# Down weights of the expert sweep issued by ScalarE in its own DMA queue, up weights by the sync engine

## The chip, the cores and the metric

The kernel runs on one core of a Trainium2 chip, in one launch. The metric is the device time of that launch in microseconds; lower is better. A core has TensorE for matrix products, VectorE, ScalarE and GpSimd for the rest, a sync engine that only waits and issues transfers, and 16 DMA engines which move the data of every queue.

## What is computed

A trunk of two layers over 512 tokens of width 1024, all in float32. Layer 0 mixes with a diagonal state-space head group beside a gated linear recurrence, layer 1 with latent attention. The change touches neither. After each mixer stands a mixture of 64 experts, of which each token takes two:

```python
def hierarchical_moe(h, w_group, b_group, w_expert, b_expert, w1, w3, w2):
    ...
    def expert_block(args):
        xb, e = args
        return (jax.nn.silu(xb @ w1[e]) * (xb @ w3[e])) @ w2[e]

    y_disp = lax.map(expert_block, (x_disp.reshape(n_blocks, MOE_BLOCK, dm), blk_expert))
    ...
```

`w1` and `w3` (1024 x 256 each) are the up weights, `w2` (256 x 1024) the down weights: 1 MiB each, so 3 MiB an expert and 192 MiB a layer, read once from HBM.

## The kernel before

**The sweep.** Each layer's experts are computed in one sweep of 19 passes (`NP`), q = 0 to 18. A pass holds two or four experts, each on its own strip of TensorE's rows; `ORDER` gives the passes' blocks: 2, 2 and 4 experts, and then four times a round of 2, 4, 4, 4. An expert's place in this order is its turn t, 0 to 63; `PASS_AT[t]` is its pass. Turns 0 to 5 are fixed experts, loaded before the sweep (`STATIC` = 6). From turn 6 on the expert's number is only known after the routing; it stands in `elist`, and an engine must load it into a register before it can issue the transfer.

Pass 1 holds turns 2 and 3, pass 2 turns 4 to 7, pass 3 turns 8 and 9, pass 4 turns 10 to 13, pass 14 turns 46 to 49, pass 15 turns 50 and 51, pass 16 turns 52 to 55, pass 17 turns 56 to 59, pass 18 turns 60 to 63.

**A pass on TensorE** (`moe_tensor`): the up products of the pass (L1687, `te_up`), the combine products of the pass before (L1724), the transposes of the next pass's token rows (L1672), the transposes of the hidden activations (L1696), the down products (L1713, `te_down`). ScalarE applies the gate function to the up products (L1777, `gate`), copies half of the next pass's rows (L1771, `rows`), and then half of the down products (L1784, `yout`); VectorE does the product of the gate (L1813), the eight additions of the pass before (L1802) and the other halves of the copies. The token rows come in by indirect transfers of GpSimd (L1652).

**The buffers.** Up weights lie in seven slots, four in `ring`, one each in `wbuf`, `extra` and `region_a`; down weights in six (`SLOTS`), four in `ring` and two in `wbuf`. So turn t's up weights may be loaded when the up products of the turn that had its slot before are done (`s_up`, `up_before(t)`, mostly t - 7), and its down weights when the down products of turn t - 6 are done (`s_dn`).

**What sets the order of the transfers.** The sync engine issues all weights, in a list written out in `moe_sync`. It is one engine: when it waits, everything behind it in the list waits too. For each pass it loads the numbers of its experts (L1904), then issues their up weights (L1876, two transfers an expert) each behind its wait, then their down weights (L1881), each behind a wait for pass `PASS_AT[t - 6]`. In the last pass the down weights come in halves (L1886). The waits of TensorE on the weights are in `te_up` (s_w13) and `te_down` (s_w2).

ScalarE issues transfers in a queue of its own too, but before the change none in the sweep: only the stores of the normed rows to `hrow` ahead of it (L2172, four of 512 KB, in runs of 4 KB a partition) and the output at the end.

Of the kernel before, what the change touches and what calls it, by code (L numbers as in the profile page):

```python
# [28 lines left out]
NE = NG * EG  # L29
# [5 lines left out]
STATIC = 6  # L35
# [12 lines left out]
def strips(block):  # L48

    if block < 2:  # L50
        return [(64 * g, 64, 2 * block + g) for g in range(2)]
    if block < 6:
        return [(64 * g, 64, 2 * block + 2 + g) for g in range(2)]
    if block == 6:
        return [(32 * g, 32, r) for g, r in enumerate((4, 5, 14, 15))]
    return [(32 * g, 32, 4 * block - 12 + g) for g in range(4)]
# [3 lines left out]
NP = len(ORDER)  # L60
NBLK = NP
TIMES = [(p, r) for p, b in enumerate(ORDER) for _, _, r in strips(b)]
WHEN = {r: t for t, (p, r) in enumerate(TIMES)}
PASS_AT = [p for p, r in TIMES]
# [33 lines left out]
def hybrid_decoder(nc, a, out):  # L98
    ctx = ExitStack()
    with ctx:  # L100
        def sb(name, shape, dt=F32):
            return ctx.enter_context(nc.sbuf_tensor(name, shape, dt))

        def sem(name):
            return ctx.enter_context(nc.semaphore(name))
# [13 lines left out]
        elist = sb("elist", [1, NE], I32)  # L119
# [63 lines left out]
        V, S, G, TE = nc.vector, nc.scalar, nc.gpsimd, nc.tensor  # L183
# [1170 lines left out]
        w2 = [ring[b][:, 2, :] for b in range(RING)] + [wbuf[:, 4096:6144], wbuf[:, 6144:8192]]  # L1354
        SLOTS = len(w2)
# [14 lines left out]
        def up_before(t):  # L1370

            return max(u for u in range(t) if UP_SLOT[u] == UP_SLOT[t])
# [14 lines left out]
        s_ec, s_er, s_el = sem("s_ec"), sem("s_er"), sem("s_el")  # L1387
# [5 lines left out]
        s_dn, s_ye = sem("s_dn"), sem("s_ye")  # L1393
# [4 lines left out]
        s_ow = [sem(f"s_ow{l}") for l in range(2)]  # L1398
# [3 lines left out]
        s_w2 = [sem(f"s_w2{b}") for b in range(SLOTS)]  # L1402
# [358 lines left out]
        def moe_scalar(l):  # L1761
            def rows(n):
                if n % NP == 0:
                    S.wait_ge(s_xtp, 2 * n + 1)
                    if n:
                        S.wait_ge(s_up, n)
                    S.activation(xtr[:, 0:4, :].rearrange("p k s -> p (k s)"), ps[:, 0, :], ACT.Copy).then_inc(s_xte, 1)
                S.wait_ge(s_xtp, 2 * n + 2)
                if n:
                    S.wait_ge(s_up, n)  # L1770
                S.activation(xtr[:, 4:8, :].rearrange("p k s -> p (k s)"), ps[:, 1, :], ACT.Copy).then_inc(s_xte, 1)  # L1771

            def gate(n):
                S.wait_ge(s_up, n + 1)
                if n:
                    S.wait_ge(s_ht, n)
                S.activation(hid, ps[:, 2, 0:DE], ACT.Silu).then_inc(s_si, 1)  # L1777

            def yout(n):
                S.wait_ge(s_dn, 2 * n + 2)  # L1780
                if n:
                    S.wait_ge(s_cb, 8 * n)
                last = n % NP == NP - 1
                S.activation(yo[:, 512:1024], ps[:, 7, :], ACT.Copy).then_inc(s_yl[l][1] if last else s_ye, 1)  # L1784

            rows(NP * l)
            for q in range(NP):
                n = NP * l + q
                gate(n)
                if 0 < q < NP - 1:  # L1790
                    rows(n + 1)
                yout(n)
                if q == 0:
                    rows(n + 1)
                if q == NP - 2:
                    extra_scalar(l, overflow(S, l))

# [77 lines left out]
                src = a[name][w][bass.ds(e, 1), :, :].rearrange("a (p k) f -> p (a k f)", k=KC)  # L1875
                nc.sync.dma_start(w13[b][:, n, :], src).then_inc(s, 16)  # L1876

        def down_weights_load(b, w, e, s):

            src = a["moe_w2"][w][bass.ds(e, 1), :, :].rearrange("a (p k) f -> p (a k f)", k=FC)  # L1880
            nc.sync.dma_start(w2[b], src).then_inc(s, 16)  # L1881

        def down_half_load(b, w, e, nh, s):

# [4 lines left out]
            up_weights_load(UP_SLOT[e], l, e, s_w13[UP_SLOT[e]])  # L1889

        def down_load(l, e):
            down_weights_load(e % SLOTS, l, e, s_w2[e % SLOTS])

        def moe_sync(l):

            SP = nc.sync
            SP.wait_ge(s_el, l + 1)
            for q in range(NP):
                n = NP * l + q
                todo = []  # L1900
                for t in range(STATIC, NE):
                    if PASS_AT[t] == q:
                        r = TIMES[t][1]
                        e = SP.value_load(elist[0:1, r:r + 1], min_val=0, max_val=NE - 1)  # L1904
                        todo.append((t, e))
                for t, e in todo:
                    if t == 6:
                        SP.wait_ge(s_fr, 2 * l + 2)
                        SP.wait_ge(s_hst, 64 * l + 64)
                    else:  # L1910
                        SP.wait_ge(s_up, NP * l + PASS_AT[up_before(t)] + 1)
                    up_weights_load(UP_SLOT[t], l, e, s_w13[UP_SLOT[t]])
                if q < NP - 1:
                    for t, e in todo:
                        SP.wait_ge(s_dn, 2 * (NP * l + PASS_AT[t - SLOTS]) + 2)
                        down_weights_load(t % SLOTS, l, e, s_w2[t % SLOTS])
                else:
                    SP.wait_ge(s_dn, 2 * (n - 1))
                    for nh in range(2):
                        for i, (t, e) in enumerate(todo):  # L1920
                            if i == 2 and nh == 0:
                                SP.wait_ge(s_dn, 2 * n)
                            down_half_load(t % SLOTS, l, e, nh, s_wl[l][nh])
# [6 lines left out]
        def overflow(eng, l):  # L1930
            eng.wait_ge(s_ov, l + 1)
            return eng.value_load(ovi[0:1, 32:33], min_val=0, max_val=OVPAIR)
# [61 lines left out]
        def extra_scalar(l, nov):  # L1994
            st = s_ostep[l]

            def body(i):
                S.wait_ge(st, STEPS * i + OUP)
                S.activation(xhid, ps[0:XR, 2, 0:DE], ACT.Silu).then_inc(st, 1)
            extra_blocks(S, l, nov, body)  # L2000
# [41 lines left out]
        def extra_sync(l):  # L2042
            SP = nc.sync
            nov = overflow(SP, l)
            with SP.If(0 < nov):
                SP.wait_ge(s_dn, 2 * (NP * l + NP - 2) + 2)
                SP.dma_start(h, hrow[l].rearrange("(c p) d -> p c d", p=P)).then_inc(s_hb[l], 16)
                with SP.Fori(0, OVPAIR) as i:
                    with SP.If(i < nov):
                        for g in range(2):  # L2050
                            e = SP.value_load(ovi[0:1, bass.ds(2 * i + g, 1)], min_val=0, max_val=NE - 1)
                            up_weights_load(2 + g, l, e, s_ow[l])
                            down_weights_load(4 + g, l, e, s_ow[l])
                        SP.wait_ge(s_ostep[l], STEPS * (i + 1))
                        SP.sem_inc(s_gate, 1)

# [6 lines left out]
        def _(sp):  # L2063
# [19 lines left out]
            for e in range(4):  # L2083
                down_load(0, e)
# [181 lines left out]
```

## Time and profile before

| | before |
|---|---|
| time, median of 3 runs | 1466.14 us (1465.83 to 1468.42) |
| the profiled execution | 1466.75 us |
| its span, first to last instruction | 1464.9 us |
| TensorE busy | 1244.7 us (85%) |
| ScalarE busy | 258.9 us (18%) |
| moved by DMA | 447.32 MB, mean 305 GB/s |
| chain of work: TensorE, DMA | 51%, 35% |
| first sweep, up products of pass 0 to the last combine | 244.9 to 720.6 us |
| second sweep | 983.1 to 1459.8 us |

The span is one profiled execution; a wait belongs to the engine that stood still, and is put down to what came last. The chain of work is followed back from the last instruction. Issues of the sync engine and of ScalarE are not counted as busy time; the time from an issue to its landing is listed apart from it. The sweeps are together some 65% of the span.

### The profile page before, as it was taken

What the parts mean: (1) busy time and instruction counts of PE and PEld (TensorE: products, weight loads), DVE (VectorE), ACT (ScalarE), POOL (GpSimd) and SP (SyncE); (2) the same over time, 40 slices, a digit from 0 to 9 for tenths busy, and PEclk for the clock granted to TensorE, in tenths of its full rate; (3) what the DMA queues carried; (4) which work ended last, traced back from release to release, by engine and by line L of the source; (5) the groups of instructions that cost most, each with busy time, mean ns of one, the idle gap of its engine ahead of it and who ended that gap; (6) DMA issues with size and microseconds to landing.
All of it is one profiled execution on the core that took longest, in us unless ns stands there. A gap on an engine that the chain in (4) does not pass through costs nothing.

```text
span 1464.9 us, 16933 instructions
## 1 busy us (share of the span) xinstructions
PE 1244.7 (85%) x6452; PEld 574.2 (39%) x6452; DVE 622.4 (42%) x1221; ACT 258.9 (18%) x521; POOL 79.5 (5%) x81
## 2 busy tenths in 40 slices
PE   6989999997786786877999999998996876877777
PEld 5556445333232232322464566453332232322232
DVE  7999126534242242232415684265432232232233
ACT  5245121000000000000336653120000000000000
POOL 2013001000000000000000000001000000000000
PEclk9999999999898898888999999999998998988899
DMA  6100937899999999999610206267999999999996
GB/s 229 57 1 31 380 124 298 336 420 420 420 420 420 421 420 420 420 407 398 250 47 11 108 23 266 108 233 296 422 419 420 420 421 421 419 420 420 416 398 238
DMA packets 78019, 447.32 MB, mean 305 GB/s; under 512 B 10607, under 2 KB 12799, under 8 KB 29424
## 3 DMA queue, kind: packets, MB, share of 16 engines
q1 hardware_dynamic: 69536, 428.54, 71.9%
q0 software_dynamic: 6384, 11.32, 2.2%
q10 hardware_dynamic: 2016, 6.34, 1.1%
q8 instruction: 54, 0.88, 0.2%
q14 instruction: 29, 0.24, 0.0%
HBM read 450.54 MB, written 6.29 MB: 312 GB/s over the span
## 4 chain that ended last, share of the span: by engine, by line
PE 51%; DMA 35%; DVE 7%; SPq 4%; issue 2%; ACT 1%; DVEq 0%; POOLq 0%; ACTq 0%
DMA ring<-in_moe_w 20%; PE ps L1687 18%; DMA region_a<-in_moe_w 12%; PE ps L1724 4%; PE ps L1047 4%; SPq L1876 3%; PE ps L939 3%; PE ps L1713 2%; PE ps L959 2%; PE ps L370 2%; PE ps L963 2%; PE ps L486 2%; PE ps L446 2%; PE ps L1033 1%; PE ps L1004 1%
## 5 line engine op out<-in xcount | busy, mean ns | idle before, releaser
L1687 PE MATMUL ps<-ring,region_b 128*32 128x512 f32 (+1 forms) x1216 | 311.7, 672 | 95.6 <-DMA ring<-in_moe_w 56.7
L1724 PE MATMUL ps<-region_b 128*128 128x512 f32 x576 | 256.8, 599 | 1.4 <-ACT region_b L1784 1.4
L1802 DVE TENSOR_TENSOR x<-ps,x 128x512 f32<-128x512 f32 x288 | 199.1, 691 | 53.5 <-PE ps L1724 49.9
L1813 DVE TENSOR_TENSOR scr<-scr,ps 128x256 f32<-128x256 f32 x38 | 16.0, 421 | 470.4 <-ACT scr L1777 470.4
L1687 PE MATMUL ps<-wbuf,region_b 128*32 128x512 f32 x288 | 154.6, 699 | 62.9 <-DMA ring<-in_moe_w 62.9
L1687 PEld LDWEIGHTS ps<-ring,region_b 128*32 128x32 f32 (+1 forms) x1216 | 82.3, 130 | 252.2 <-issue 249.6
L1724 PEld LDWEIGHTS ps<-region_b 128*128 128x128 f32 x576 | 106.5, 190 | 152.0 <-issue 148.8
L1687 PE MATMUL ps<-extra,region_b 128*32 128x512 f32 x288 | 154.6, 699 | 0.0
L1713 PE MATMUL ps<-ring,scr 128*32 128x512 f32 (+1 forms) x704 | 130.9, 596 | 15.0 <-DVE scr L1819 15.0
L1687 PE MATMUL ps<-region_a,region_b 128*32 128x512 f32 x256 | 140.5, 712 | 0.0
L1777 ACT ACTIVATE scr<-ps 128x256 f32<-128x256 f32 x38 | 14.6, 383 | 460.1 <-PE ps L1687 460.1
L1687 PEld LDWEIGHTS ps<-wbuf,region_b 128*32 128x32 f32 x288 | 34.6, 126 | 123.8 <-issue 123.8
L1713 PE MATMUL ps<-wbuf,scr 128*32 128x512 f32 (+1 forms) x320 | 72.6, 596 | 7.1 <-DVE scr L1819 7.1
L1771 ACT ACTIVATE region_b<-ps 128x512 f32<-128x512 f32 x38 | 22.7, 597 | 262.2 <-PE ps L1672 262.2
L1826 DVE COPY region_b<-ps 128x512 f32<-128x512 f32 x38 | 26.3, 691 | 77.2 <-PE ps L1713 77.2
L1713 PEld LDWEIGHTS ps<-ring,scr 128*32 128x32 f32 (+1 forms) x704 | 33.3, 116 | 65.8 <-issue 45.3
L370 PE MATMUL ps<-region_b,wbuf 128*128 128x512 f32 x128 | 55.8, 594 | 0.0
L1784 ACT ACTIVATE region_b<-ps 128x512 f32<-128x512 f32 x38 | 22.7, 597 | 155.0 <-PE ps L1713 155.0
L494 DVE TENSOR_TENSOR x<-ps,x 128x512 f32<-128x512 f32 x16 | 10.9, 690 | 77.3 <-PE ps L486 44.5
L1652 POOL DMA_INDIRECT scr<-hrow,blkidx x18 | 18.1, 1004 | 440.3 <-PE ps L1672 355.7
L1652 POOL DMA_INDIRECT region_b<-hrow,blkidx x18 | 18.0, 1000 | 340.1 <-PE ps L1672 339.5
L370 PEld LDWEIGHTS ps<-region_b,wbuf 128*128 128x128 f32 x128 | 24.1, 190 | 30.1 <-issue 29.9
(328 smaller groups left out, 1581.4 us busy)
## 6 DMA issues: line engine op xcount, KB each, us to landing
ring<-in_moe_w SPq DMA_DIRECT2D x232, 1024.0 KB, 21.3
wbuf<-in_moe_w SPq DMA_DIRECT2D x76, 1024.0 KB, 19.3
extra<-in_moe_w SPq DMA_DIRECT2D x36, 1024.0 KB, 21.5
region_a<-in_moe_w SPq DMA_DIRECT2D x32, 1024.0 KB, 23.6
ring<-in_moe_w SPq DMA_DIRECT2D x16, 512.0 KB, 10.3
wbuf<-in_ev_w_in SPq DMA_DIRECT2D x3, 2048.0 KB, 14.8
wbuf<-in_ev_w_out SPq DMA_DIRECT2D x2, 2048.0 KB, 14.5
hrow<-region_a ACTq DMA_DIRECT2D x8, 512.0 KB, 10.4
```

Source lines behind the costliest of these rows:

```text
L370: last = TE.matmul(ps[:, bank, :], w[:, k, m * P:(m + 1) * P], hT[:, k, :], start=k == 0, stop=k == KC - 1)
L446: TE.matmul(ps[:, 4 + (n + 2) % 4, :], gT[:, k, (n // 2) * P:(n // 2 + 1) * P], wout0[n % 2][:, MT + k, :], start=k == 0, stop=False)
L486: last = TE.matmul(ps[:, 4 + (n + 2) % 4, :], ya[:, k, (n // 2) * P:(n // 2 + 1) * P], wout0[n % 2][:, k, :], start=False, stop=k == MT - 1)
L939: last = TE.matmul(ps[:, UBANK[2 * c + n], 0:HW], hT[:, k, c * P:(c + 1) * P], win[n][:, k, :], start=k == 0, stop=k == KC - 1)
L959: last = TE.matmul(bank, cT[:, k, cc], wuq[:, k, n * 512:(n + 1) * 512], start=k == 0, stop=k == 2)
L1047: last = TE.matmul(ps[:, n, :], oT[:, k, (n // 2) * P:(n // 2 + 1) * P], wout[n % 2][:, k, :], start=k == 0, stop=k == KC - 1)
L1652: G.indirect_dma_start(xin[q % 2], None, hrow[l], bass.IndirectOffsetOnAxis(ap=blkidx[:, b:b + 1], axis=0), bounds_check=T - 1, oob_is_err ...
L1687: last = TE.matmul(ps[r, 2, :], xtr[:, k, r], up_weights(UP_SLOT[t], k), start=k == 0, stop=k == KC - 1)
L1713: last = TE.matmul(ps[r, 6 + nh, :], hidT[:, f, r], w2[t % SLOTS][:, at:at + 512], start=f == 0, stop=f == FC - 1)
L1724: TE.matmul(ps[:, SUMS[i % 4], :], back[:, i // 2, :], yo[:, (i % 2) * 512:(i % 2 + 1) * 512], start=True, stop=True).then_inc(s_cb, 1)
L1802: V.tensor_tensor(xs, ps[:, SUMS[i % 4], :], xs, ALU.add).then_inc(s_ca, 1)
L1876: nc.sync.dma_start(w13[b][:, n, :], src).then_inc(s, 16)
```

## The change

Turns 6 to 59's down weights leave the sync engine's list. ScalarE issues them instead, in a new step `next_down(q)` behind its copy of the down products of pass q: for each turn t whose slot pass q has freed it loads the number of the expert and issues the transfer. It needs no wait for that, as the copy has waited for the same down products. In pass 0 the step comes behind the copy of pass 1's rows as well, and behind a new wait for the expert list. The down weights of the last pass stay with the sync engine, in halves, and so do turns 0 to 5.

```diff
+            def next_down(q):
+                for t in range(STATIC, NE):
+                    if PASS_AT[t - SLOTS] == q and PASS_AT[t] < NP - 1:
+                        r = TIMES[t][1]
+                        e = S.value_load(elist[0:1, r:r + 1], min_val=0, max_val=NE - 1)
+                        down_weights_load(S, t % SLOTS, l, e, s_w2[t % SLOTS])
+
             rows(NP * l)
             for q in range(NP):
                 n = NP * l + q
...
                 yout(n)
                 if q == 0:
                     rows(n + 1)
+                    S.wait_ge(s_el, l + 1)
+                next_down(q)
                 if q == NP - 2:
                     extra_scalar(l, overflow(S, l))
...
-        def down_weights_load(b, w, e, s):
+        def down_weights_load(eng, b, w, e, s):
 
             src = a["moe_w2"][w][bass.ds(e, 1), :, :].rearrange("a (p k) f -> p (a k f)", k=FC)
-            nc.sync.dma_start(w2[b], src).then_inc(s, 16)
+            eng.dma_start(w2[b], src).then_inc(s, 16)
...
-                if q < NP - 1:
-                    for t, e in todo:
-                        SP.wait_ge(s_dn, 2 * (NP * l + PASS_AT[t - SLOTS]) + 2)
-                        down_weights_load(t % SLOTS, l, e, s_w2[t % SLOTS])
-                else:
+                if q == NP - 1:
```

The other calls of `down_weights_load` get `nc.sync` as their first argument and do what they did.

On the sync engine, at the sweep's start, before: turns 8 and 9's up weights (slots 1 and 2 of `ring`, two transfers each), then their down weights (`in_moe_w2`) behind pass 1, and after them the up weights of turn 10 (slot 3), each line behind the wait it shows:

```order
L1876 ISA [waits s_up]
L1876 DMA ring1<-in_moe_w1 128x2048
L1876 DMA ring1<-in_moe_w3 128x2048
L1876 ISA [waits s_up]
L1876 DMA ring2<-in_moe_w1 128x2048
L1876 DMA ring2<-in_moe_w3 128x2048
L1881 DMA ring2<-in_moe_w2 128x2048 [waits s_dn]
L1881 DMA ring3<-in_moe_w2 128x2048 [waits s_dn]
...
L1876 ISA [waits s_up]
L1876 DMA ring3<-in_moe_w1 128x2048
```

The same place now (line numbers are those of the changed file):

```order
L1885 ISA [waits s_up]
L1885 DMA ring1<-in_moe_w1 128x2048
L1885 DMA ring1<-in_moe_w3 128x2048
L1885 ISA [waits s_up]
L1885 DMA ring2<-in_moe_w1 128x2048
L1885 DMA ring2<-in_moe_w3 128x2048
...
L1885 ISA [waits s_up]
L1885 DMA ring3<-in_moe_w1 128x2048
```

Between turn 9's up weights and turn 10's, only the loads of four expert numbers are left.

On the sync engine, near the sweep's end, before: the last of pass 17's up weights (turn 59, slot 3 of `ring`), behind it turns 56 to 59's down weights, and then pass 18's first up weights (turn 60, `wbuf`):

```order
L1876 ISA [waits s_up]
L1876 DMA ring3<-in_moe_w1 128x2048
L1876 DMA ring3<-in_moe_w3 128x2048
L1881 DMA ring2<-in_moe_w2 128x2048 [waits s_dn]
L1881 DMA ring3<-in_moe_w2 128x2048 [waits s_dn]
L1881 DMA wbuf<-in_moe_w2 128x2048 [waits s_dn] x2
...
L1876 ISA [waits s_up]
L1876 DMA wbuf<-in_moe_w1 128x2048
```

There, too, the three lines of `in_moe_w2` are gone now, and the order of the up weights is the same. On ScalarE, in passes 1 and 2, before:

```order
L1777 ACTIVATE scr<-ps 128x256 [waits s_ht,s_up]
L1771 ACTIVATE region_b<-ps 128x512 [waits s_up,s_xtp]
L1784 ACTIVATE region_b<-ps 128x512 [waits s_cb,s_dn]
L1777 ACTIVATE scr<-ps 128x256 [waits s_ht,s_up]
```

and now, from pass 1's gate to pass 2's:

```order
L1777 ACTIVATE scr<-ps 128x256 [waits s_ht,s_up]
L1771 ACTIVATE region_b<-ps 128x512 [waits s_up,s_xtp]
L1784 ACTIVATE region_b<-ps 128x512 [waits s_cb,s_dn]
L1790 TENSOR_LOAD elist
L1790 ISA x2
L1890 ISA
L1890 DMA ring2<-in_moe_w2 128x2048
L1790 TENSOR_LOAD elist
L1790 ISA x2
L1890 ISA
L1890 DMA ring3<-in_moe_w2 128x2048
L1777 ACTIVATE scr<-ps 128x256 [waits s_ht,s_up]
```

Between the copy of the down products (L1784) and the next gate (L1777) there are now two loads of an expert's number with an issue behind each; in most passes there are four. Behind pass 15's copy the same two slots are filled, for turns 56 and 57.

## Rows read from the trace of the kernel before

**Rows 1.** The page: GB/s in 40 slices; the main queue (packets, MB, share).

```profile
GB/s 229 57 1 31 380 124 298 336 420 420 420 420 420 421 420 420 420 407 398 250 47 11 108 23 266 108 233 296 422 419 420 420 421 421 419 420 420 416 398 238
...
q1 hardware_dynamic: 69536, 428.54, 71.9%
```

**Rows 2.** Waits: who waited for what: us in total, times, longest us.

```profile
PE ps L1687 <- DMA ring<-in_moe_w: 119.7, 16, 12.5
...
SPq L1881 <- PE ps L1713: 204.9, 25, 11.4
```

**Rows 3.** Stretches: busy us (instructions) by engine, PEclk, DMA share, GB/s.

```profile
275.00:280.00 5.00, 4.41 (x24) 2.35 (x24) 2.74 (x5) 0.60 (x1) 1.00 (x1) 1.00 0.44 176
...
400.00:420.00 20.00, 14.82 (x56) 6.01 (x52) 8.02 (x13) 1.58 (x3) 1.00 (x1) 1.00 1.01 419
...
640.00:645.00 5.00, 4.89 (x24) 1.35 (x28) 0.00 (x0) 0.00 (x0) 0.00 (x0) 0.50 1.01 418
```

**Rows 4.** Timeline, sync engine, first sweep: start us, us, instruction.

```profile
260.52 9.85 SPq L1876 DMA_DIRECT2D ring<-in_moe_w  x4
281.82 0.81 SPq L1881 DMA_DIRECT2D ring<-in_moe_w  x2
285.49 0.82 SPq L1876 DMA_DIRECT2D ring<-in_moe_w  x2
```

**Rows 5.** DMA issues: KB, us to landing; issued at 288.99, then at 216.26 us.

```profile
wbuf<-in_moe_w SPq DMA_DIRECT2D x1, 1024.0 KB, 8.6
...
wbuf<-in_moe_w SPq DMA_DIRECT2D x1, 1024.0 KB, 5.1
```

**Rows 6.** The chain of work at the two sweeps' ends: start us, us, what.

```profile
640.11 9.86 PE ps L1687 x64
...
650.55 19.95 DMA ring<-in_moe_w
...
670.74 9.86 PE ps L1687 x64
...
689.38 3.69 PE ps L1713 x32
...
700.87 7.05 PE ps L1687 x64
...
1410.15 8.85 PE ps L1687 x64
...
1440.03 7.11 PE ps L1687 x64
```

**Rows 7.** Down-weight issues (L1881) from 612.4 us, then from 651 us.

```profile
L1881 SPq DMA_DIRECT2D ring<-in_moe_w x2: 2073/2076/2078, 618.3 to 620.5; - x2
...
DMA to landing us min/median/max: 29.2/29.7/32.1
...
DMA to landing us min/median/max: 21.9/22.9/23.9
```

**Rows 8.** Timeline of the sync engine near pass 16's end.

```profile
662.41 1.22 SPq L1881 DMA_DIRECT2D wbuf<-in_moe_w  x2
```

**Rows 9.** The sync engine's loads of expert numbers (L1904): ns min/median/max, start us.

```profile
L1904 SPq TENSOR_LOAD <-elist x116: 260/267/467, 245.0 to 1405.8; - x116
L1904 SPq FUSED_REGOPS  x116: 147/152/181, 245.5 to 1406.1; - x116
```

**Rows 10.** Timeline of ScalarE between pass 2's copy and pass 3's gate.

```profile
301.27 0.60 ACT L1784 ACTIVATE region_b<-ps 128x512 f32<-128x512 f32 x1 [3.90 <-PE ps L1713]
308.26 0.38 ACT L1777 ACTIVATE scr<-ps 128x256 f32<-128x256 f32 x1 [6.40 <-PE ps L1687]
```

**Rows 11.** Landing: down weights issued at 218.40, at 218.90; the four row stores (L2172).

```profile
wbuf<-in_moe_w SPq DMA_DIRECT2D x1, 1024.0 KB, 17.1
...
wbuf<-in_moe_w SPq DMA_DIRECT2D x1, 1024.0 KB, 20.4
...
DMA to landing us min/median/max: 9.8/13.8/15.5
```

More of the change, by code:

```diff
@@ L1891, in down_load @@
         def down_load(l, e):
-            down_weights_load(e % SLOTS, l, e, s_w2[e % SLOTS])
+            down_weights_load(nc.sync, e % SLOTS, l, e, s_w2[e % SLOTS])
         def moe_sync(l):
@@ L2052, in extra_sync @@
                             up_weights_load(2 + g, l, e, s_ow[l])
-                            down_weights_load(4 + g, l, e, s_ow[l])
+                            down_weights_load(nc.sync, 4 + g, l, e, s_ow[l])
                         SP.wait_ge(s_ostep[l], STEPS * (i + 1))
```

## The prediction

> **What bounds the kernel now.** I read the page first, for the two expert sweeps, then the waits, then stretches of a few microseconds, and last the chain of work at each sweep's end. On the page [rows 1] the transfer rate climbs to 420 GB/s in the eighth of 40 slices and stays there to the end of the sweep, in both layers, and nearly all of it goes through one queue, the sync engine's. In the waits [rows 2] TensorE's up products (L1687) wait 119.7 us, in 16 waits, for up weights in `ring`. The second row says that the sync engine stood 204.9 us in front of down-weight issues (L1881) waiting for down products (L1713). That looks like the prize, but it is none by itself: while it stood there, the DMA engines had work. In the stretch from 400 to 420 us [rows 3] their share is 1.01 at 419 GB/s, although TensorE is idle a quarter of the time. So the middle of a sweep is bound by bytes: 1 MiB takes 1.0486 MB / 420 GB/s = 2.5 us, one expert 7.5 us, a pass of four experts 30 us, against some 19.5 us of TensorE. An issue that comes earlier can gain only where the DMA engines are idle, or where it changes which bytes come first.
>
> They are idle at one place: right at a sweep's start. Between 275 and 280 us the share is 0.44 [rows 3]. The cause stands in the sync engine's issues [rows 4]: turn 9's up weights go out at 269.5 us (the end of the row of four that starts at 260.52), then turn 8's and 9's down weights only at 281.82, when pass 1's down products are done, and turn 10's up weights behind them at 285.49, although their slot came free with turn 9's.
>
> **Part 1, the start.** With the down weights gone from the sync engine's list, turn 8's up weights go out right behind turn 7's, and turn 10's at about 270.5 instead of 285.5. The amount released by 289 us is the same 14 MiB in both kernels; what differs is how much of it is still in the queue. Turn 11's first MiB is issued at 289 us and lands 8.6 us later, where one that finds an empty queue takes 5.1 us [rows 5]. So 3.5 us of backlog stood ahead of it; the second sweep starts in the same order, and I take the same. In the changed kernel the last thing ahead is turn 9's down weights, issued by ScalarE at about 283 to 284, and done at 283.8 + 5 = 288.8: the backlog is gone. **Gain: 2 x 3.5 = 7.0 us**, if the bytes stay the bound to the end.
>
> **Part 2, the order at the end.** The bytes cease to bound at pass 17 (turns 56 to 59). The chain [rows 6] shows turn 59's second half issued at 650.55, landing 19.95 us later at 670.50, and from 670.74 on TensorE without a pause: up products 9.86 us, its down products from 689.38, pass 18's up products from 700.87. So what counts is how many bytes go ahead of turn 59's up weights. Before, in one queue, turn 56's and 57's down weights are behind them: issued at 651.0 and 651.5, landed 21.9 and 23.9 us later [rows 7], so 2.4 and 4.9 us after. In the changed kernel ScalarE issues these two as soon as pass 15 is done, near 632, some 20 us earlier, and in a queue of their own. With equal turns of the two queues they have landed before 670. **Cost: 2 MiB, 5.0 us.** Turns 58 and 59 are released by pass 16's end and mostly don't get ahead. Net, turn 59's up weights land 5.0 - 3.5 = 1.5 us later, at 672.0.
>
> The same happens one pass earlier, more strongly: turn 55's up weights landed just before 640.11, and turns 52 to 55's down weights behind them, the last issued at 620.5 and landed over 29.2 us later [rows 7], near 650.0. All four go ahead now: +10.1 - 3.5 = +6.6 us, and with turns 56 and 57 fully ahead too +11.6. Pass 16 then starts at 646.7 to 651.7 instead of 640.1. From its start to the end of its down products went 22.3 us (to 662.4, where the sync engine issued the down weights that waited for them [rows 8]), so TensorE is ready for pass 17 at 669.0 to 674.0. Pass 17 starts with the later of this and 672.0: **at 672.2 to 674.0, middle 673.1, +2.4 us.**
>
> But it has then waited 3 us at the most, and before 8.3. The stretch at 640 to 645 us, after an idle stretch, was granted 0.50 [rows 3], the lower of the two levels (1.2 instead of 2.4 GHz), and such up products took 9.86 us against 7.1 where TensorE had been busy (the last row of [rows 6]). If the clock holds, pass 17's take 2.8 us less; in the second sweep (8.85 us, the row of 1410.15) 1.8. There pass 18 also waited 0.8 us for its up weights (1440.03 against 1410.15 + 8.85 + the 20.3 from 680.6 to 700.87), and those now go out before pass 16's end, not after. Sum of part 2 and 1: first sweep +2.4 - 2.8 = -0.4; second +2.4 - 1.8 - 0.8 = -0.2. **Together -0.6 us.** The rest of the sweep pays nothing: pass 17's down weights are due 18.7 us after its start.
>
> **Part 3, ScalarE.** It gains 54 issues in each sweep (turns 6 to 59), each with a load of the expert's number, which on the sync engine takes 0.27 + 0.15 us [rows 9], some 0.55 with the gaps between, and then 0.38 for the issue. Four are 0.8 + 4 x 1.0 = 4.8 us after pass 2's copy starts at 301.27; its next work, pass 3's gate, starts at 308.26 [rows 10], 7.0 us later. So they are hidden, by 2.2 us. In pass 0 they come behind the copy for pass 1's rows, so turn 6's and 7's down weights leave at about 263, some 5 us later; they are used in pass 2. The sync engine is freed of the same, which nobody waits for. ScalarE's new wait on s_el is long met (the sync engine's first load behind the same wait is at 245.0 [rows 9]). The price if the cover fails: in the full queue the sync engine's issues took 2.07 us [rows 7]; four of them on ScalarE make 0.8 + 4 x 2.6 = 11.2 us, the gate 4.2 us late, and behind it VectorE's product and its eight additions, for which TensorE's combine waits. I take 0, as ScalarE's queue never holds over 6 MiB; 4.2 us per sweep is the other end. Gathers of token rows get a smaller share beside two queues; they are issued a pass and more ahead.
>
> **How the queues share** is the one thing that the trace of before shows only aslant. While ScalarE's four row stores (issued from 224.3, landing 9.8 to 15.5 us later) ran beside turns 4 and 5's down weights, the latter landed at 235.5 and 239.3, 3.8 us apart instead of 2.5 [rows 11]: the sync engine kept two thirds, ScalarE's queue got one. Those stores have runs of 4 KB (1024 numbers a partition), the weights of 8 KB; taking one run in turn from each gives just that 2 to 1, and for two queues of weights 1 to 1. That is the value I take; 1 to 2 is kept as a bound. The Trainium skill (DMA: Bandwidth & Descriptors, Queues, rings and completion order) says that each engine goes round the queues that have work, packet by packet; by that rule, too, up and down weights get half each, and the row agrees with it. The same page (Issuing engines are not separate DMA queues) speaks against the change: transfers of several issuers interleave on the same 16 engines, and a second issuer saves only issuing time. Taken alone it would make the time of this change 0 but for the start's hole; the middle stretches agree with it.
>
> **Rivals.** *Faster, the order costs nothing:* the two down weights don't get ahead of turn 59's, since pass 15 and its release slip too, and only the start's gain is left: -7.0 us, and up to -4.6 more by the clock, -11.6; I take -8: 1458. For it: in the changed kernel pass 15 itself may be late. Against: 20 us of lead is much. *Slower, ScalarE's queue starves:* at one third each MiB of down weights takes 7.7 us. From 302 us (turn 10) 50 MiB to turn 59 are 385 us, to 687, and 15 gathers of half a MiB add 19: landed at about 708, where pass 17's down products began at 689.38. TensorE then waits for down weights, which is not among its waits now; it decides from a share under about 0.34 (302 + 50 x 7.3 + 19 + 2 = 688). Price up to 19 a sweep, less what the up weights win with two thirds (the passes before run earlier, and release the down slots earlier); I take 7: +14, 1480. *Slower, ScalarE late:* issues stall as above, 4.2 us in each sweep: +8.4, 1474.5. *The rate changes:* two queues of the same runs could move by 1% either way, of 2 x 380 us: 7.6. *It does nothing*, as the page's rule has it: 1466.1, inside the forecast's own case, with which it shares its chance.
>
> **The numbers.** The profiled execution took 1466.75 us with a span of 1464.9; -0.6 gives 1466.15; the median of the runs shown is 0.6 below that execution, so 1465.5. Since the unpriced terms (more sharing for gathers, later landing of the last part of a transfer) only cost, I say 1466.0. Chances: forecast 0.37, order free 0.24, starving 0.12, ScalarE late 0.16, rate 0.11 by halves. So faster by over 0.2% (2.9 us, about what the measurement can tell from nothing) 0.29; within 0.37; slower 0.34. The range leaves out the starving queue and the extreme of the gain: 1455 to 1477.
>
> **What would show it.** Share of the DMA engines at 275 to 285 and 1015 to 1025 us near 0.8 or more: part 1. Turn 59's up weights landing at about 672, pass 16 starting at 647 to 652, pass 17 with no long wait and up products near 7.1 us: part 2. ScalarE's gates right behind TensorE's up products in passes 3 to 5, and its issues near 0.4 us: part 3. TensorE waiting at L1713 for down weights would be the starving queue. Wrong it would be if the rate in the middle is not 420 GB/s, or if the last passes wait as long as before.

## The result: slower by 0.7%, just outside the range

| | before | after |
|---|---|---|
| time, median | 1466.43 us (1465.83 to 1468.42) | 1477.06 us (1476.63 to 1478.7) |
| ratio, 95% interval | | 1.0072 (1.0055 to 1.0090) |
| the profiled execution, its span | 1466.75, 1464.9 us | 1478.7, 1476.8 us |

The forecast was 1466.0 with 1455 to 1477, and the likeliest case was no change. The change costs 10.6 us.

**The middle is as forecast.** The page of after, with the transfer rate in 40 slices and its two queues of weights, against [rows 1]:

```profile
GB/s 227 57 1 34 401 124 299 305 411 420 421 419 421 421 416 420 418 406 375 243 38 20 103 27 275 95 249 315 400 420 421 420 420 420 419 410 410 420 377 217
...
q1 hardware_dynamic: 53984, 315.29, 52.7%
q10 hardware_dynamic: 17568, 119.59, 19.7%
```

The rate is again 420 GB/s, so two queues together (q1 is the sync engine's, q10 ScalarE's) are no faster and no slower than one. What is lower is the eighth and the ninth slice (305 and 411 instead of 336 and 420) and their like in the second layer (315 and 400 instead of 296 and 422, in a kernel that is 7 us late by then). That points at the sweep's start, which comes next.

**ScalarE is out of the matter.** Its timeline in after, between pass 2's copy and pass 3's gate, against [rows 10]:

```profile
306.85 0.60 ACT L1784 ACTIVATE region_b<-ps 128x512 f32<-128x512 f32 x1 [3.90 <-PE ps L1713]
307.81 1.40 ACTq L1890 DMA_DIRECT2D wbuf<-in_moe_w  x2
309.90 2.00 ACTq L1890 DMA_DIRECT2D ring<-in_moe_w  x2
313.85 0.38 ACT L1777 ACTIVATE scr<-ps 128x256 f32<-128x256 f32 x1 [6.40 <-PE ps L1687]
```

Four issues take 4.1 us and end 2 us ahead of the gate, which starts 7.0 us after the copy, as before. The other passes are alike: all 38 gates start 0.04 to 0.07 us behind the up products, in after and in before, and the closest issue ends 1.6 us ahead of its gate. The waits of after, against [rows 2]:

```profile
PE ps L1687 <- DMA ring<-in_moe_w: 126.8, 14, 18.8
...
PE ps L1687 <- DMA region_a<-in_moe_w: 39.1, 6, 9.1
...
PE ps L1672 <- DMA scr<-hrow,blkidx: 10.7, 2, 5.8
...
SPq L1885 <- PE ps L1687: 674.6, 36, 28.8
```

The sync engine's stand in front of down products is gone, and another has taken its place, in front of up products. No wait of L1713 for a transfer is there. But the third row is one that my argument never mentions: TensorE waits twice, once in each sweep, for token rows, 5.8 and 4.9 us.

**The sweep's start.** The same stretch in the two kernels: TensorE at pass 1's transposes and up products, first before and then after:

```profile
260.41 1.16 PE L1672 MATMUL ps<-con,scr 128*128 128x128 f32 x8 [2.06 <-DMA scr<-hrow,blkidx]
262.26 7.09 PE L1687 MATMUL ps<-ring,region_b 128*64 128x512 f32 x32 [0.69 <-ACT region_b L1771]
```

```profile
263.45 1.97 PE L1672 MATMUL ps<-con,scr 128*128 128x128 f32 x8 [5.75 <-DMA scr<-hrow,blkidx]
266.11 8.83 PE L1687 MATMUL ps<-ring,region_b 128*64 128x512 f32 x32 [0.69 <-ACT region_b L1771]
```

The wait for the rows was there before, 2.06 us long, and is 5.75 us now. The landing of that gather (L1652, issued at 254.6 us by GpSimd), the transfer alone:

```profile
scr<-hrow,blkidx POOLq DMA_INDIRECT x1, 8.9
```

Before, it was issued at 255.21 and landed 5.16 us later. Turn 8's up weights stood behind turn 6's and 7's down weights then, at 260.52 [rows 4]. Now nothing holds them, the sync engine issues them at 253.63 and 254.07, 0.9 and 0.5 us ahead of the gather, and the gather shares the engines with 2 MiB more. The stretches of after that answer to [rows 3]:

```profile
265.00:270.00 5.00, 4.31 (x12) 1.21 (x13) 4.17 (x16) 0.60 (x1) 0.99 (x1) 0.54 0.52 172
275.00:280.00 5.00, 5.00 (x12) 2.25 (x13) 3.73 (x6) 0.37 (x1) 0.00 (x0) 1.00 0.79 282
285.00:290.00 5.00, 5.00 (x40) 1.49 (x40) 4.23 (x5) 0.60 (x1) 0.00 (x0) 1.00 0.66 228
400.00:420.00 20.00, 19.41 (x93) 7.71 (x92) 8.47 (x14) 1.58 (x3) 1.00 (x1) 1.00 1.01 418
```

The idle stretch at 275 us is mostly filled (0.79, before 0.44), as part 1 wanted. But with pass 1 late, its slots come free late, and new idle stretches stand at 265 (0.52, before 1.01) and 285 us (0.66, before 1.01).

**The sweep's end.** The chain of work of after, first sweep, against [rows 6]:

```profile
651.71 8.90 PE ps L1687 x64
...
661.20 17.11 DMA ring<-in_moe_w
678.31 0.24 issue
678.55 9.09 PE ps L1687 x64
...
696.41 3.69 PE ps L1713 x32
...
707.91 7.05 PE ps L1687 x64
```

Turn 59's second half lands at 678.31, before at 670.50. ScalarE's down weights of turns 56 and 57 left at 645.48 and 646.53 and landed 12.8 and 16.7 us later, ahead of it; before they landed 2.4 and 4.9 us behind it. The forecast had them leave near 632 us. Pass 15 ended at 644.8, 12.9 us later than before, so their lead over the issue of turn 59's second half (661.20) was 15 us and not 20, and that was still enough. The stretch in which pass 17 waits and starts:

```profile
675.00:680.00 5.00, 1.45 (x8) 0.46 (x12) 0.00 (x0) 0.00 (x0) 0.00 (x0) 0.58 1.01 423
```

TensorE is idle for two thirds of it, and the granted clock is near the lower level.

**The account.** Starts of the up products in the profiles, in us, give two stretches of a sweep: pass 0 to pass 2, and pass 2 to pass 18. Each cell has the first sweep and the second.

| kernel | pass 0 to 1 | pass 0 to 2 | pass 2 to 18 |
|---|---|---|---|
| before | 17.4, 17.9 | 36.8, 38.9 | 419.1, 418.1 |
| after | 21.9, 21.0 | 43.1, 42.0 | 420.5, 420.4 |

My theory before any experiment: the rows of pass 1 (about +4 a sweep) and the order at the end (+5) cost, the filled idle stretch gives (-3.5) and the clock gives nothing back. The rivals: a ScalarE that delays its own work; a second queue that costs in itself; a loss that is made wholly at one end.

### The profile page after: what moved, and what is told of

Read it like the earlier page. It is cut to its first block, busy times and chain, and to the rows that moved or that the text cites. A ratio compares the mean times of both kernels' runs of the same rounds, so it can differ in the third digit from the quotient of the medians.

```text
span 1476.8 us, 17367 instructions
## 1 busy us (share of the span) xinstructions
PE 1240.0 (84%) x6452; PEld 571.9 (39%) x6452; DVE 622.8 (42%) x1221; ACT 259.3 (18%) x521; POOL 79.9 (5%) x81
## 4 chain that ended last, share of the span: by engine, by line
PE 52%; DMA 36%; DVE 7%; issue 2%; SPq 2%; ACT 1%; DVEq 0%; POOLq 0%; ACTq 0%
DMA ring<-in_moe_w 20%; PE ps L1687 18%; DMA region_a<-in_moe_w 14%; PE ps L1724 5%; PE ps L1047 4%; PE ps L939 3%; PE ps L1713 2%; PE ps L959 2%; PE ps L370 2%; PE ps L963 2%; PE ps L446 2%; PE ps L486 2%; SPq L1885 1%; PE ps L1033 1%; DMA scr<-hrow,blkidx 1%
## 5 line engine op out<-in xcount | busy, mean ns | idle before, releaser
L1687 PE MATMUL ps<-ring,region_b 128*32 128x512 f32 (+1 forms) x1216 | 308.2, 669 | 79.2 <-DMA region_a<-in_moe_w 39.1
L1687 PE MATMUL ps<-wbuf,region_b 128*32 128x512 f32 x288 | 149.8, 680 | 88.5 <-DMA ring<-in_moe_w 88.5
L1687 PE MATMUL ps<-extra,region_b 128*32 128x512 f32 x288 | 149.9, 681 | 0.0
L1713 PE MATMUL ps<-ring,scr 128*32 128x512 f32 (+1 forms) x704 | 130.9, 596 | 15.1 <-DVE scr L1828 15.1
L1687 PE MATMUL ps<-region_a,region_b 128*32 128x512 f32 x256 | 135.7, 691 | 0.0
L1777 ACT ACTIVATE scr<-ps 128x256 f32<-128x256 f32 x38 | 14.6, 384 | 465.6 <-PE ps L1687 465.6
L1713 PE MATMUL ps<-wbuf,scr 128*32 128x512 f32 (+1 forms) x320 | 72.6, 596 | 7.1 <-DVE scr L1828 7.1
L1713 PEld LDWEIGHTS ps<-ring,scr 128*32 128x32 f32 (+1 forms) x704 | 33.3, 116 | 65.9 <-issue 45.9
L1784 ACT ACTIVATE region_b<-ps 128x512 f32<-128x512 f32 x38 | 22.7, 597 | 155.1 <-PE ps L1713 155.1
L1652 POOL DMA_INDIRECT scr<-hrow,blkidx x18 | 18.1, 1007 | 479.7 <-PE ps L1672 395.1
L1652 POOL DMA_INDIRECT region_b<-hrow,blkidx x18 | 18.0, 1002 | 326.7 <-PE ps L1672 326.1
```

The costliest lines, as they stand in the source:

```text
L1652: G.indirect_dma_start(xin[q % 2], None, hrow[l], bass.IndirectOffsetOnAxis(ap=blkidx[:, b:b + 1], axis=0), bounds_check=T - 1, oob_is_err ...
L1687: last = TE.matmul(ps[r, 2, :], xtr[:, k, r], up_weights(UP_SLOT[t], k), start=k == 0, stop=k == KC - 1)
L1713: last = TE.matmul(ps[r, 6 + nh, :], hidT[:, f, r], w2[t % SLOTS][:, at:at + 512], start=f == 0, stop=f == FC - 1)
```

## The experiments

They were run in three rounds, on three different chips, each with runs of the kernel before beside them: 1465.1 us (median of 13) for experiments 1, 2, 11 and 12, 1465.5 (24) for 4, 6, 8 and 10, 1465.9 (29) for 3, 5, 7 and 9. Each ratio goes by the runs of its own round, and where kernels of different rounds are compared, the ratios are. Down weights are "downs", up weights "ups".

**1. The rows alone, in one queue.** The kernel before with nothing else changed than turn 8's ups ahead of turns 6 and 7's downs:

```diff
-                for t, e in todo:
+                ups = [x for x in todo if x[0] != 8]
+                if q == 2:
+                    r = TIMES[8][1]
+                    ups.append((8, SP.value_load(elist[0:1, r:r + 1], min_val=0, max_val=NE - 1)))
+                for t, e in ups:
```

> The kernel before (1466.4 us), one queue, but turn 8's up weights go out right behind turn 7's, ahead of turn 6 and 7's down weights. ScalarE issues nothing. Theory G: pass 1's rows land near 264 instead of 260.4, pass 1 starts 3 to 4 us later with up products of 8.8 us instead of 7.1, pass 2 at about 287, and the time rises by 3 to 5 us a sweep, to 1473 to 1477. Theories O and S: no change, 1466 to 1467.

1472.34 us, ratio 1.0047 (1.0029 to 1.0066): +7 us, a little under what was expected. No second queue and no ScalarE are in it. The gather took 8.25 and 7.93 us. TensorE at pass 1:

```profile
261.20 1.16 PE L1672 MATMUL ps<-con,scr 128*128 128x128 f32 x8 [3.45 <-DMA scr<-hrow,blkidx]
263.05 8.67 PE L1687 MATMUL ps<-ring,region_b 128*64 128x512 f32 x32 [0.69 <-ACT region_b L1771]
```

Pass 2 stands 41.5 and 42.3 us behind pass 0, and from pass 2 to 18 it is as before (418.7, 418.0). So two MiB issued too early, in the old queue, cost over half of what the whole change does.

**2. The rows held, in the changed kernel.** The sync engine waits, ahead of turn 8's ups, until pass 1's rows have landed:

```diff
+                if q == 3:
+                    SP.wait_ge(s_xi[1], 16 * (NP // 2 * l + 1))
                 for t, e in todo:
```

> The changed kernel (1477.06 us), but the sync engine waits until pass 1's token rows have landed before it issues turn 8's up weights; all else stays. Theory G (turn 8's early up weights stand ahead of the gather of pass 1's rows, 8.85 us to landing instead of 5.16, and put passes 1 to 3 back by 5.6 us): the gather lands in some 5.2 us, pass 1 starts at 262.3 and pass 2 at 281.7 in the first sweep, turn 11's up weights are issued at 289 into an empty queue, and the time falls by 5 to 6 us a sweep, to 1465 to 1468. Theory O (the down weights that now go ahead of up weights near the sweep's end cost it): at most 1 us is won, 1476. Theory S (ScalarE's issues hold up its copies and gates): no change, 1477.

1469.47 us, ratio 1.0033 (1.0016 to 1.0049). That is 1.5 above the top of what was expected. The gather took 5.96 and 5.05 us again, and pass 2 stood at 40.1 and 38.2. Some 5.7 of the 10.6 us are gone, the rest is not; pass 2 to 18 is 420.4 and 417.3. The second sweep is worth a look: pass 17 waited only 1.6 us there, and its up products took 7.1 us.

In both of these kernels the first sweep's pass 1 ran its up products in 8.7 to 8.8 us, where before showed 7.1. That needed a second look at the kernel before.

**3. The kernel before once more.**

> The kernel before once more, for a second profile of it: pass 1 started 17.4 us after pass 0 in the first sweep of the profile shown, with up products of 7.0 us, where kernels with the same start showed 18.8 to 19.0 and 8.7 to 8.9. If that was this one execution, the second profile shows about 18.9 and 8.9, pass 2 some 40 us behind pass 0 instead of 36.8; if it is the kernel, 17.4 and 7.0 again. Time 1465, within 1.5 us.

1465.14 us. TensorE at pass 1 of its first sweep, and of its second:

```profile
261.74 9.34 PE L1687 MATMUL ps<-ring,region_b 128*64 128x512 f32 x32 [0.69 <-ACT region_b L1771]
```

```profile
1001.17 7.09 PE L1687 MATMUL ps<-ring,region_b 128*64 128x512 f32 x32 [0.69 <-ACT region_b L1771]
```

So 7.1 and 8.6 in the first profile, 9.3 and 7.1 in the second: with the start of before, pass 1 falls on either side of the lower clock from one execution to the next, and pass 2 then stands 36.8 to 40.3 us behind pass 0. One profile isn't enough for this stretch. Six sweeps with the start and the end of before (these two kernels and experiment 5) give 38.3 in the mean, and 418.4 (417.8 to 419.1) from pass 2 to 18. After stands at 42.6 and 420.4: **+4.3 and +2.0 a sweep**, 12.6 in both, of a span that grew by 11.9. The first of these is the less certain. In all twenty sweeps, of ten kernels, whose pass 1 had its rows on time, pass 2 stands 38.8 us behind pass 0 in the mean, in the eight whose rows were late (after and experiments 1, 6 and 11) 42.3, so +3.5.

**4. The order at the end alone, in one queue.** The kernel before; only turns 56 and 57's downs go out ahead of turn 59's ups:

```diff
+                numbers = dict(todo)
                 for t, e in todo:
+                    if t == 59:
+                        for d in (56, 57):
+                            SP.wait_ge(s_dn, 2 * (NP * l + PASS_AT[d - SLOTS]) + 2)
+                            down_weights_load(d % SLOTS, l, numbers[d], s_w2[d % SLOTS])
...
                     for t, e in todo:
+                        if t in (56, 57):
+                            continue
```

> Kernel before, one queue, start untouched: only the down weights of turns 56 and 57 are issued ahead of turn 59's up weights (as soon as turn 58's up weights are out and pass 15 is done). The order term alone: turn 59's up weights land 5.0 us later in each sweep, near 675.5 instead of 670.5, pass 17 starts as much later, its down products wait for nothing: +8 to +10 us in all, 1473 to 1475. Rival (the order costs nothing, since TensorE or another wait ends last): 1465, within 1.5 us.

1477.18 us, ratio 1.0076 (1.0062 to 1.0091): +11.6, as much as the whole change and 2 us more than expected, from two transfers a sweep that changed places with two others. The chain of work:

```profile
649.96 25.80 DMA ring<-in_moe_w
...
676.15 9.74 PE ps L1687 x64
```

Pass 2 to 18 is 423.4 and 423.0, so +4.9 a sweep, and the order term of 5.0 has its size. The clock gave nothing back: pass 17's up products took 9.7 and 9.9 us.

**5. ScalarE's own work alone.** The kernel before; ScalarE gets `next_down` without its transfers, so it reads the numbers and waits for the list:

```diff
+            def next_down(q):
+                for t in range(STATIC, NE):
+                    if PASS_AT[t - SLOTS] == q and PASS_AT[t] < NP - 1:
+                        r = TIMES[t][1]
+                        e = S.value_load(elist[0:1, r:r + 1], min_val=0, max_val=NE - 1)
...
                 if q == 0:
                     rows(n + 1)
+                    S.wait_ge(s_el, l + 1)
+                next_down(q)
```

> The kernel before, its 54 transfers a sweep all on the sync engine; ScalarE only reads the 54 experts' numbers and waits once for the list, and issues nothing. ScalarE's own time alone: my step said hidden, 1465, within 1.5 us. Rival (ScalarE late at its gates): up to 4.2 us a sweep, 1469 to 1474.

1466.58 us, ratio 1.0000 (0.9983 to 1.0017). Nothing, for the loads; that the issues are hidden as well is what the timeline and the gates of after show, above.

**6. The start of the change alone.** Only turns 6 to 13's downs by ScalarE; the sync engine issues the rest behind its ups as before:

```diff
-                    if PASS_AT[t - SLOTS] == q and PASS_AT[t] < NP - 1:
+                    if t < 14 and PASS_AT[t - SLOTS] == q and PASS_AT[t] < NP - 1:
...
+                if q < NP - 1:
+                    for t, e in todo:
+                        if not (t < 14):
+                            SP.wait_ge(s_dn, 2 * (NP * l + PASS_AT[t - SLOTS]) + 2)
+                            down_weights_load(SP, t % SLOTS, l, e, s_w2[t % SLOTS])
```

> Of the changed kernel only the start: ScalarE issues the down weights of turns 6 to 13, the sync engine those of turns 14 to 59 behind their up weights, as before. The order at the sweep's end is that of before. Theory (the loss at the start is the late rows of pass 1, the rest of the loss is the order at the end): pass 2 starts 3 to 6 us later than before, the end adds nothing: 1468 to 1472, some 5 to 8 us under the changed kernel on this chip. Rival (the whole loss is made at the start): 1475. Rival (two queues in the middle cost): 1465.

1469.08 us, ratio 1.0023 (1.0010 to 1.0035). Pass 2 at 42.7 and 42.2, as in after; pass 2 to 18 in 416.4 and 415.2. The first is the price of the rows, the second is the first sight of the gain of part 1: 415.8 against 418.4, **-2.6 us a sweep**. A late pass 2 does not shorten what follows by itself: in experiment 1 it was as late, and the rest took 418.7 and 418.0. Against after, which shares this start, what is left is 420.4 - 415.8 = +4.6: the order at the end, again. By the times it is less, (10.6 - 3.4) / 2 = 3.6 a sweep, and by the time of experiment 4 more, 5.8.

**7. The same with the rows held** as in experiment 2:

> The same with only turns 6 to 13 on ScalarE and all the rest on the sync engine as before. Theory (the middle of the sweep is bound by bytes, so who issues there is worth nothing; what is gained is the filled idle stretch at the start): as the one-queue kernel with turn 10's up weights ahead, 1461, within 2. Rival (the second queue wins something in the middle, since the sync engine's waits no longer hold up its list): 1464 to 1466, worse than the kernel with turns 6 to 55 on ScalarE.

1461.19 us, ratio 0.9967 (0.9953 to 0.9981), faster than before. Against experiment 6 (0.9967 and 1.0023) the rows are worth 8.2 us here, 4.1 a sweep.

**8. The rows held, and only the end given back.** Turns 6 to 55's downs by ScalarE, 56 to 59's by the sync engine, with the wait of experiment 2:

```diff
+                    if t < 56 and PASS_AT[t - SLOTS] == q and PASS_AT[t] < NP - 1:
...
+                if q < NP - 1:
+                    for t, e in todo:
+                        if not (t < 56):
+                            SP.wait_ge(s_dn, 2 * (NP * l + PASS_AT[t - SLOTS]) + 2)
+                            down_weights_load(SP, t % SLOTS, l, e, s_w2[t % SLOTS])
```

> The changed kernel with turn 8's up weights held until pass 1's rows have landed, and the down weights of turns 56 to 59 again issued by the sync engine behind turn 59's up weights, as before. With the rows held alone the time was 1469.5. Theory (what is left of the loss there is the order at the end, 2 MiB ahead of turn 59's up weights): pass 17 starts 3 to 5 us earlier than in that kernel, 1460 to 1465. Rival (the rest of that loss lies elsewhere): 1469 to 1471.

1462.31 us, ratio 0.9970 (0.9956 to 0.9984). Against experiment 2 four transfers a sweep are worth 7.2 us by the medians and 9.2 by the ratios. Turn 59's second half landed at 667.82, and pass 17 waited for nothing and held the clock:

```profile
666.99 3.64 PE ps L1713 x32
...
670.62 6.91 PE ps L1687 x64
```

It lies within the runs' spread of experiment 7, which has the whole middle of the sweep on the sync engine: who issues there is worth nothing.

**9. Turns 52 to 55 given back too** (the bound 56 becomes 52):

> As the kernel of 1462.3 (turn 8's up weights behind pass 1's rows, ScalarE issues down weights, turns 56 to 59 by the sync engine), but turns 52 to 55 too go back to the sync engine, behind turn 55's up weights. There pass 16 started at 648.3 with 4 MiB of down weights ahead of its last up weights, and pass 17 then waited for TensorE, not for its weights (landed 667.8, started 670.4). Theory of the order: pass 16 starts some 6 to 8 us earlier, pass 17 at the landing of turn 59's up weights, 1.5 to 3 us earlier in each sweep: 1456 to 1459. Rival (the clock takes it back: pass 17 waits again and runs its up products at the lower level, 9.8 instead of 7.1): 1461 to 1464.

1460.74 us, ratio 0.9965 (0.9952 to 0.9978), 1.6 better than 8 by the medians and 0.7 by the ratios, inside the noise. The forecast gain was missed. Pass 16 did start 12 us earlier in the first sweep, counted from pass 2 (354.0 against 366.0), and pass 17 only 1.7 (386.5 against 388.2), with up products of 9.9 us instead of 7.1. The gain was given back, mostly by the wait and the clock, as the rival had it, though its 1461 to 1464 is just missed too.

**10. The idle stretch filled in one queue.** The kernel before; turn 10's ups go out ahead of turns 8 and 9's downs, long after pass 1's gather:

```diff
-                for t, e in todo:
+                ups = [x for x in todo if x[0] != 10]
+                if q == 3:
+                    r = TIMES[10][1]
+                    ups.append((10, SP.value_load(elist[0:1, r:r + 1], min_val=0, max_val=NE - 1)))
+                for t, e in ups:
```

> Kernel before, one queue, everything on the sync engine; only turn 10's up weights go out ahead of the down weights of turns 8 and 9, so the idle stretch of the DMA engines at 275 to 280 us is filled and nothing goes ahead of pass 1's token rows that did not before. Start's theory (the 3.5 us of backlog ahead of turn 11's up weights are worth 3.5 us a sweep if nothing else moves): 1465 - 7 = 1458, between 1457 and 1460, with turn 11's first MiB landing in about 5 us and pass 18 some 3.5 us earlier in both sweeps. Rival (the hole is worth nothing, something later is the bound): 1465, within 1.5 us. Rival that GpSimd's rows for pass 2 now queue behind the 2 MiB: 1468.

1461.23 us, ratio 0.9971 (0.9959 to 0.9982): -4.3, where 7 were expected. The stretches of this kernel, against 0.44 and 0.54 before:

```profile
275.00:280.00 5.00, 5.00 (x20) 2.72 (x18) 4.16 (x7) 0.14 (x1) 0.00 (x0) 1.00 1.01 423
280.00:285.00 5.00, 4.40 (x25) 1.35 (x28) 2.92 (x6) 1.05 (x2) 1.00 (x1) 1.00 0.85 342
```

Turn 11's first MiB landed 5.09 us after its issue, as forecast, but 270 to 275 us has only 0.54 (before 1.02): part of the idle stretch has moved. Pass 2 to 18 took 416.6 and 415.3, 2.4 less than 418.4.

**11. Turns 56 and 57 held back in ScalarE's queue**, until its copy of pass 16's down products, and all else as in after:

```diff
-                    if PASS_AT[t - SLOTS] == q and PASS_AT[t] < NP - 1:
+                    if (PASS_AT[t - SLOTS] if t < 56 else NP - 3) == q and PASS_AT[t] < NP - 1:
```

> The changed kernel (1477.06 us), but turn 56's and 57's down weights are issued behind pass 16's copy, with 58's and 59's, so that they stand behind turn 59's up weights again. Theory O: turn 59's up weights land 5.0 us earlier (673.3 instead of 678.3 in the first sweep), pass 17 starts at 673 to 674 without a wait over 1 us and its up products take 7.1 us: 5 to 7 us a sweep, 1463 to 1467. Theory G alone: the end was bound by TensorE or by the same bytes anyway, under 2 us a sweep, 1473 to 1477.

1488.06 us, ratio 1.0159 (1.0135 to 1.0183), where 1463 to 1467 was expected: some 13 us worse than after, by the ratios. Turn 59's second half landed at 672.98, 5.3 us earlier than in after: the order term, for a third time. But the downs that were held go out at 675 to 678 us, share with pass 18's ups, and are now waited for. The wait, and the chain at pass 17:

```profile
PE ps L1713 <- DMA wbuf<-in_moe_w: 18.9, 2, 10.5
```

```profile
678.03 21.41 DMA wbuf<-in_moe_w
699.68 5.70 PE ps L1713 x32
```

**12. The sync engine still waits where the downs stood.** The changed kernel, with the old waits left in the sync engine's list and nothing behind them:

```diff
-                if q == NP - 1:
+                if q < NP - 1:
+                    for t, e in todo:
+                        SP.wait_ge(s_dn, 2 * (NP * l + PASS_AT[t - SLOTS]) + 2)
+                else:
```

> The changed kernel, ScalarE still issues the down weights in its own queue, but the sync engine waits at the place of each down weight for the same down products as before, so its up weights leave when they did before. It tells the queue from the freed sync engine. Theory G: turn 8's up weights leave at 260 again and pass 1 starts at 262 to 263; the hole at 275 to 285 us is as before; the end pays only what the down weights ahead cost: 1466 to 1472. Theory O: the cost is in the second queue, 1474 to 1478. Theory S: as the changed kernel, 1477.

1485.39 us, ratio 1.0148 (1.0119 to 1.0177), +20, and no theory had expected it. In the middle the DMA engines ran out of work; a stretch of this kernel against 420 GB/s in after:

```profile
440.00:500.00 60.00, 39.50 (x244) 14.91 (x244) 16.05 (x26) 3.16 (x6) 1.99 (x2) 0.84 0.92 378
```

Before, the same waits were free as far as the middle goes: experiments 7 and 8, with and without them there, took the same time. I read the difference so (no run takes it apart): there, each wait let out downs that kept the engines at work; here ScalarE has sent these already, and they have landed when the sync engine comes to its ups. A wait that costs nothing in one arrangement costs 20 us in another.

## Why the prediction was wrong

**The step that failed** is the last sentence on ScalarE: the gathers "are issued a pass and more ahead". The later ones are. Pass 1's, the only one that matters, is issued 10.3 us after pass 0 starts and was on the path before already. I had listed that "turn 8's up weights go out right behind turn 7's" as a mere move, and didn't ask what was issued next to them. Price: 3.5 to 4.3 us a sweep by the profiles (by the times of experiments 1, 2 and 7 against 6: 3.6, 2.9 and 4.1), some 7 to 8 in all, against zero.

**Part 1, the gain at the start**, was right in mechanism and over-sized: 3.5 us a sweep forecast, 2.6 measured from pass 2 on (experiment 6; 2.4 in 10, and 2.8 in 7). Turn 11's ups do land in the 5.1 us of an empty queue, in after and in 10, but are issued later in after by the start's loss (294.57 instead of 288.99), and part of the idle stretch moves rather than closes.

**Part 2, the order at the end**, was right in its gross size: 5.0 forecast, and 4.9, 4.6 and 5.3 measured (experiments 4, 6 against after, 11). Pass 16 started at 651.7, the top of 646.7 to 651.7, with some 5.6 us of that from the start; counted from pass 2 it is +6.0, just under the forecast +6.6, so that the start at the top of the range was luck. What failed beside the rows is the clock's rebate, -2.8 and -1.8. It hung on pass 17 waiting 3 us at the most. It waited 5.6 and 6.6 us (in the first sweep the down products of pass 16 ended at 673.0, turn 59 landed at 678.3), and its up products took 9.1 us in both sweeps, with a granted clock of 0.58 at 675 to 680 us. The rebate exists: in experiment 8, where pass 17 waits for nothing, they took 7.1 us in both sweeps, and so they did in experiment 2's second sweep, where it waited 1.6 us. The 0.8 of pass 18 did come back: from pass 17's down products to pass 18 went 11.4 us in after's second sweep, 12.3 before. It is inside the measured +4.6.

**Part 3** was right in what it says of ScalarE itself: gates on time, and the loads worth 0. **The queues' shares** came out as forecast. Four downs issued at 346.39 to 349.50 us, with the sync engine's queue full, landed at 355.57, 360.55, 366.77 and 371.74, 5 to 6 us apart, twice the 2.5 of one queue alone. The Trainium skill (DMA: Bandwidth & Descriptors, Queues, rings and completion order) has the DMA engines go round the queues packet by packet, and half for each is what this spacing shows. What follows from it is worse than it sounds: a queue of its own is also a place near the front. Turn 56's down in after, issued at 645.48 in ScalarE's queue, landed at 658.30, ahead of three of the four transfers that the sync engine had issued at 632.51 to 633.98 (they landed at 657.68 to 672.89).

The terms of a sweep, in us (first and second sweep where they differ):

| term | forecast | measured |
|---|---|---|
| rows of pass 1 | 0 | +3.5 to +4.3 |
| idle stretch filled | -3.5 | -2.6 |
| order at the end | +5.0 | +4.6 to +4.9 |
| pass 17 bound by TensorE | +0.9 | 0 |
| clock given back at pass 17 | -2.8, -1.8 | 0 |
| pass 18's wait given back | 0, -0.8 | 0, -0.9, inside the order's |
| sum | -0.4, -0.2 | +5.5 to +6.6 |

Twice the measured sum is 11.0 to 13.2; the span grew by 11.9 and the median by 10.6.

**The rivals.** "The order costs nothing" fell with experiments 4 and 11, though pass 15 did slip as it said, "ScalarE late" with 5, the timeline and the gates, "starving" with the waits, "the rate changes" with the page. The Trainium skill's rule (same page, Issuing engines are not separate DMA queues) is that a second issuer only saves the time of issuing. By it the change would be near zero, and it measured +10.6 us. The trace agrees with it for the rate (420 GB/s in both kernels); the loss came from which bytes landed first.

Open stays in part how much of the rows' term is the longer gather itself and how much the clock that falls while TensorE waits, as no run held the clock and delayed the rows. The gather took 8.3 us in the mean of the eight late sweeps and 5.6 in the twenty others, 2.7 more. Pass 1's up products took 8.4 to 9.3 us in all eight; in the twenty others they took 7.1 in five and 8.6 to 9.6 in the rest, so the means differ by 0.4 us only.

## What to carry to other kernels

Where a queue is full, moving a transfer to another queue, or taking a wait off the engine that issues, is above all a change of order. For each moved issue list what it now overtakes, small transfers of other engines included, and look for the one that a compute engine is waiting for in that moment. Where the middle is bound by bytes, the gain lies in the idle stretches alone, and one moved row of the old list (experiment 10, -4.3 us) gave as much as the second queue did with both of its losses mended (-3.2 to -5.2).

## What the runs showed of the hardware

- A gather of half a MiB in GpSimd's queue landed 5.05 to 5.99 us after its issue (pass 1, ten kernels) with turn 7's ups under way, and 7.9 to 8.9 with turn 8's 2 MiB issued as well, in kernels with one queue of weights and with two (experiments 1, 6 and 11, and after).
- The short wait ahead of pass 1 sometimes brings the lower clock and sometimes not: the same code gave up products of 7.1, 8.6, 9.3 and 7.1 us in four sweeps, behind waits of 2.1, 2.6, 2.6 and 0.7 us. From pass 0 to pass 2 these sweeps took 36.8 to 40.3 us.
- ScalarE's issues stayed at 0.34 us at the median of 108 (the longest took 1.2), though in the full queue of before the sync engine's took over 2 us each [rows 7].
